# One expert block's bias row fetched and spread a block ahead, and the first two bias banks written at another place in ScalarE's program

**Profiler page.** One profiled execution on the slowest core, in us unless ns is written; L12 is line 12 of the kernel. 1 busy time (PEld: TensorE's weight loads), 2 busy tenths in 40 slices (PEclk: granted clock), 3 DMA queues, 4 the chain that ended last, 5 costly groups with the idle time before them and its releaser, 6 DMA issues.

```text
span 2064.2 us, 26261 instructions
## 1 busy us (share of the span) xinstructions
PE 2018.9 (98%) x9156; PEld 1601.7 (78%) x9156; DVE 1539.6 (75%) x1433; ACT 1189.2 (58%) x1182; POOL 494.7 (24%) x246
## 2 busy tenths in 40 slices
PE   8999999999999999999999999989999999999998
PEld 4865478888888888888888888858888878888887
DVE  5987499999999999999999999985684443333333
ACT  3132277878787878787878788854115632221222
POOL 0005325353434343434343434300000000000000
PEclk9999999999999999999999999999999999999999
DMA  6232599999999999999999999941131213222321
GB/s 228 92 143 89 207 394 407 392 397 378 392 381 391 382 389 380 385 377 390 382 386 386 385 385 383 386 150 69 63 107 70 82 41 113 102 102 83 121 82 41
DMA packets 79078, 521.92 MB, mean 253 GB/s; under 512 B 10368, under 2 KB 10896, under 8 KB 22160
## 3 DMA queue, kind: packets, MB, share of 16 engines
q1 hardware_dynamic: 66560, 484.14, 59.1%
q0 software_dynamic: 8912, 29.57, 5.7%
q10 hardware_dynamic: 3552, 7.46, 1.1%
HBM read 500.53 MB, written 18.60 MB: 251 GB/s over the span
## 4 chain that ended last, share of the span: by engine, by line
PE 84%; issue 5%; POOL 4%; DVE 3%; ACT 2%; DMA 2%; SPq 0%; POOLq 0%; DVEq 0%; ACTq 0%
PE bank L1141 24%; PE bank L1143 23%; PE bank L1142 23%; PE bank L1133 4%; POOL room L600 3%; PE bank L1482 1%; PE bank L1150 1%; ACT bank L842 1%; PE bank L1290 1%; DMA ring<-in_wmoe 1%; PE bank L1330 1%; PE bank L1179 1%; PE bank L1561 1%; PE bank L1542 1%; PE bank L1577 1%
## 5 line engine op out<-in xcount | busy, mean ns | idle before, releaser
L1897 DVE TENSOR_TENSOR ring_r<-ring,room_r 128x2048 fp32r<-128x2048 f32 x384 | 862.5, 2286 | 80.4 <-ACT room_r L774 80.4
L774 ACT ACTIVATE room_r<-ring 128x2048 fp32r<-128x2048 f32 x384 | 724.2, 1911 | 39.3 <-PE bank L1143 34.8
L1142 PE MATMUL bank<-ring_r,room_r 128*128 128x512 f32 x1744 | 679.2, 389 | 0.0
L1141 PE MATMUL bank<-room_r 128*128 128x512 f32 x1576 | 628.9, 399 | 15.8 <-ACT bank L842 13.0
L1143 PE MATMUL bank<-room_r 128*128 128x512 f32 x1568 | 611.8, 390 | 0.0
L1142 PEld LDWEIGHTS bank<-ring_r,room_r 128*128 128x128 f32 x1744 | 327.9, 188 | 66.9 <-issue 3.1
L1141 PEld LDWEIGHTS bank<-room_r 128*128 128x128 f32 x1576 | 295.9, 188 | 88.5 <-issue 29.2
L1143 PEld LDWEIGHTS bank<-room_r 128*128 128x128 f32 x1568 | 294.3, 188 | 63.0
L1141 PE MATMUL bank<-room_r,ring_r 128*128 128x512 f32 x520 | 203.5, 391 | 1.8 <-DVE ring_r L2059 0.9
L1143 PE MATMUL bank<-room_r,ring_r 128*128 128x512 f32 x512 | 199.3, 389 | 0.0
L604 POOL COPY idx_row<-places 96x1 uint32 (+1 forms) x32 | 106.9, 3340 | 267.3 <-DMA sum_rows<-room,idx_row 267.3
(11 more groups left out here) (292 smaller groups left out, 2290.0 us busy)
## 6 DMA issues: line engine op xcount, KB each, us to landing
ring<-in_wmoe SPq DMA_DIRECT2D x384, 1024.0 KB, 10.7
ring<-in_wf SPq DMA_DIRECT2D x33, 1024.0 KB, 4.8
ring<-in_wd SPq DMA_DIRECT2D x7, 2048.0 KB, 9.4
ring<-in_wp SPq DMA_DIRECT2D x14, 1024.0 KB, 4.8
ring<-in_wo SPq DMA_DIRECT2D x2, 2048.0 KB, 8.7
ring<-in_wd SPq DMA_DIRECT2D x2, 1024.0 KB, 9.3
room<-in_xtok ACTq DMA_DIRECT2D x1, 2048.0 KB, 12.6
h_rows<-room POOLq DMA_DIRECT2D x4, 512.0 KB, 3.0
```

The lines of the kernel that those rows point to most:

```text
L774: act.activation(w_hi[pair(first, s_)], raw_w[ORDER[s_]], ACT.Copy)\
L1141: pe.matmul(out, x_hi, w_hi, start=start, stop=False, skip_group_check=True)
L1142: pe.matmul(out, x_hi, w_lo, start=False, stop=False, skip_group_check=True)
L1897: dve.tensor_tensor(w_lo[i], raw_w[i], w_hi[pair(first, s_)].bitcast(F32), ALU.subtract)\
```

**Timings so far.**

| what | value |
|---|---|
| median of three executions | 2065.71 us (2065.46 to 2068.47) |
| span of the profiled execution | 2064.2 us |
| TensorE matmul, busy | 2018.9 us, 98% |
| TensorE weight load, busy | 1601.7 us, 78% |
| VectorE, busy | 1539.6 us, 75% |
| ScalarE, busy | 1189.2 us, 58% |
| GpSimd, busy | 494.7 us, 24% |
| granted TensorE clock | nine tenths or more in every slice |
| chain that ended last | TensorE 84%, issue 5%, GpSimd 4%, VectorE 3% |
| of it, GpSimd's line 600 | 3% of the span |

**Task.**

```python
def moe_ffn(h, router_w, router_b, w_gate_up, b_gate_up, w_down, b_down):
    ...
    def expert_block(args):
        xb, e = args
        gu = xb @ w_gate_up[e] + b_gate_up[e]
        gate, up = jnp.split(gu, 2, axis=-1)
        gate = jnp.minimum(gate, SWIGLU_LIMIT)
        up = jnp.clip(up, -SWIGLU_LIMIT, SWIGLU_LIMIT)
        act = (up + 1.0) * gate * jax.nn.sigmoid(SWIGLU_ALPHA * gate)
        return act @ w_down[e] + b_down[e]
    ...

    ffn = moe_ffn(h, router_w[i], router_b[i], w_gate_up[i], b_gate_up[i], w_down[i], b_down[i])
    ple = jax.nn.sigmoid(h @ ple_w_gate[i]) * (p[i] @ ple_w_proj[i])
    x = layer_norm(DEEPNORM_ALPHA * h + ffn + ple, ln2_g[i], ln2_b[i])
```

**Patch.** The bias row of block b + 1 is loaded while block b's weights are queued (after piece 3), not at the head of block b + 1's loads. GpSimd spreads it in block b, after the gather for block b + 1 and once both bias writes of block b are through, ahead of the output of block b - 1; it waits for its own spread. ScalarE writes the bias of block b's banks 0 and 1 one place earlier, ahead of the split of the second piece, and waits for the activations of block b - 1's first half instead of for the low part of the gathered rows. Before the loop, each engine reads the block counts before the last embedding gate, and ScalarE writes block 0's first two bias banks ahead of that gate's evacuation. VectorE has one wait more after the loop.

```diff
             def block_loads(b, first):
...
-                if not first:
-                    sp.wait_ge(s["bias_spread"], b)
-                sp.dma_start(bias_row, a["bgu"][bass.ts(expert, 1), :]).then_inc(s["bias_in"], 16)
+                if first:
+                    sp.dma_start(bias_row, a["bgu"][bass.ts(expert, 1), :]).then_inc(s["bias_in"], 16)
                 for i in range(PIECES):
...
+                    if i == (PIECES - 1 if first else 3):
+                        following = sp.value_load(meta[0:1, bass.ds(b + 1, 1)], min_val=0, max_val=E - 1)
+                        sp.wait_ge(s["bias_spread"], b + 1)
+                        sp.dma_start(bias_row, a["bgu"][bass.ts(following, 1), :]).then_inc(s["bias_in"], 16)
...
                 pool.partition_broadcast(bias_wide, bias_row).then_inc(s["bias_spread"], 1)
+                wait_counted("bias_spread", b + 1)
...
             def block_pool(b, first):
                 wait_counted("rows_in", b * 16 + 16)
-                if not first:
-                    spread_bias(b, first)
                 wait_counted("xt_ready", b + 1)
                 gather(b + 1)
+                wait_counted("rows_in", b * 16 + 32)
+                spread_bias(b + 1)
                 if not first:
                     rows_out(b - 1)
...
             def seeds(b, c, first=False):
                 if c == 0:
                     act.wait_ge(s["bias_spread"], b + 1)
                     if first:
                         act.wait_ge(s["bdn_done"], 5)
                     else:
-                        act.wait_ge(s["x_lo"], b + 1)
+                        act.wait_ge(s["act_ready"], b * CHUNKS - 1)
...
             for g in range(2 * TT):
                 if g == 2 * TT - 1:
+                    act.wait_ge(s["meta_ready"], 3)
+                    T = act.value_load(...)
+                    last = act.value_load(...)
                     act.wait_ge(s["pleg_ready"], 2 * TT)
                     gathered_hi(0)
+                    seeds(0, 0, True)
                 ple_gate(g)
...
-            seeds(0, 0, True)
             for s_ in (1, 4, 5):
                 split_hi(0, s_, True)
...
                 split_hi(b, 0)
                 sigmoids(b - 1, 1)
                 gathered_hi(b)
+                seeds(b, 0)
                 split_hi(b, 1)
-                seeds(b, 0)
                 split_hi(b, 2)
...
```

More of the change, by code:

```diff
@@ L593, in gather, with spread_bias @@
                     .then_inc(s["rows_in"], 16)
-            def spread_bias(b, first):
+            def spread_bias(b, first=False):
                 wait_counted("bias_in", b * 16 + 16)
@@ L794, in gathered_hi, with seeds @@
                 ins.then_inc(s["x_hi"], 1)
+            def seeds(b, c, first=False):
+                if c == 0:
+                    act.wait_ge(s["bias_spread"], b + 1)
+                    if first:
+                        act.wait_ge(s["bdn_done"], 5)
+                    else:
+                        act.wait_ge(s["act_ready"], b * CHUNKS - 1)
+                elif first:
+                    act.wait_ge(s["bdn_done"], 7)
+                else:
+                    act.wait_ge(s["act_ready"], b * CHUNKS)
+                for h in range(2):
+                    q = 2 * c + h
+                    ins = act.activation(bank[q][:, :], bias_wide[:, q * 512:(q + 1) * 512], ACT.Identity if h else ACT.Copy,
+                                         **(dict(bias=ones[:, 0:1]) if h else {}))
+                ins.then_inc(s["seeded"], 1)
             for g in range(2 * TT):
                 if g == 2 * TT - 1:
+                    act.wait_ge(s["meta_ready"], 3)
+                    T = act.value_load(meta[0:1, META_T:META_T + 1], min_val=LEAST_BLOCKS, max_val=BLOCKS)
+                    last = act.value_load(meta[0:1, META_LAST:META_LAST + 1], min_val=LEAST_BLOCKS - 1, max_val=BLOCKS - 1)
                     act.wait_ge(s["pleg_ready"], 2 * TT)
                     gathered_hi(0)
+                    seeds(0, 0, True)
                 ple_gate(g)
@@ L809, in _ @@
                     act.activation(bdn_parts, bdn, ACT.Copy).then_inc(s["bdn_parts"], 1)
-            act.wait_ge(s["meta_ready"], 3)
-            T = act.value_load(meta[0:1, META_T:META_T + 1], min_val=LEAST_BLOCKS, max_val=BLOCKS)
-            last = act.value_load(meta[0:1, META_LAST:META_LAST + 1], min_val=LEAST_BLOCKS - 1, max_val=BLOCKS - 1)
             def sigmoids(b, c):
@@ L1313, in _ @@
                 else:
+                    pe.wait_ge(s["meta_ready"], 3)
+                    T = pe.value_load(meta[0:1, META_T:META_T + 1], min_val=LEAST_BLOCKS, max_val=BLOCKS)
+                    last = pe.value_load(meta[0:1, META_LAST:META_LAST + 1], min_val=LEAST_BLOCKS - 1, max_val=BLOCKS - 1)
                     ple_gate(g)
@@ L1319, in _ @@
                 bias_down(2 * g - 7)
-            pe.wait_ge(s["meta_ready"], 3)
-            T = pe.value_load(meta[0:1, META_T:META_T + 1], min_val=LEAST_BLOCKS, max_val=BLOCKS)
-            last = pe.value_load(meta[0:1, META_LAST:META_LAST + 1], min_val=LEAST_BLOCKS - 1, max_val=BLOCKS - 1)
             pe.wait_ge(s["ple_parts"], 2 * TT - 1)
@@ L1926, in _ @@
                 if g == 2 * TT - 1:
+                    dve.wait_ge(s["meta_ready"], 3)
+                    T = dve.value_load(meta[0:1, META_T:META_T + 1], min_val=LEAST_BLOCKS, max_val=BLOCKS)
+                    last = dve.value_load(meta[0:1, META_LAST:META_LAST + 1], min_val=LEAST_BLOCKS - 1, max_val=BLOCKS - 1)
                     gathered_lo(0)
@@ L1932, in _ @@
                 biased(2 * g - 7)
-            dve.wait_ge(s["meta_ready"], 3)
-            T = dve.value_load(meta[0:1, META_T:META_T + 1], min_val=LEAST_BLOCKS, max_val=BLOCKS)
-            last = dve.value_load(meta[0:1, META_LAST:META_LAST + 1], min_val=LEAST_BLOCKS - 1, max_val=BLOCKS - 1)
             def turned_lo(b, c):
@@ L2084, in _ @@
             step.mark(dve.memset(AT, 0.0))
+            dve.wait_ge(s["bias_spread"], T + 1)
             for j in range(4):
```

**Outcome.** Slower: a run takes 0.59% more time than it did.

The changed kernel took 2078.53 us (median of 4, 2077.61 to 2080.73) beside 2066.07 us for the kernel before: a ratio of 1.0059, 95% interval 1.0045 to 1.0074. The forecast was 2054 us, so the sign was wrong. The profiled executions have spans of 2075.7 us and 2064.2 us, both at a granted clock of 0.997 or more.

What follows compares the result with a forecast made beforehand. TensorE was taken as the limit in the expert loop. Savings of 10.6 us at 31 block starts and 1.2 at the head, 11.8 us together, led to 2054 us, with 2047 to 2063 in 8 of 10 cases.

Steps and rivals of the forecast that it cites:

- The bias write leaves TensorE's path: At each block's start in the expert loop: TensorE no longer waits for ScalarE's bias write, 10.6 us at 31 blocks.
- the loop's branch: At the block boundary: branch and restart of TensorE's queue may keep some of the 0.47 us lost there.
- 0.34 us a block, 10.6 us in all: At the start of 31 blocks: TensorE's wait for the bias write, counted as saved, 0.34 us each, 10.6 us.
- The head is worth 1.2 us: Loop's head: TensorE waited 2.44 us, but the second piece's split comes only about 1.2 us earlier, so 1.2 counted.
- What then ends last is the low part of the gathered rows, over 2 us early: Block's start: with spread and bias write gone, these rows end last, at 942.04, over 2 us before TensorE asks.
- The spread beside VectorE's long subtractions could slow it: In the loop: GpSimd's 2.3 us spread now runs beside VectorE's subtractions, could slow it and make the weights late.
- the way to the other side: VectorE loses about 0.5 us in 31 blocks, boundary keeps 0.34: about 2080 us; slower by over 0.2%, chance 0.06.

**Why the prediction was wrong.**

The main cause is that the spread of the bias row, 2.3 us of GpSimd, was moved from beside VectorE's reads of PSUM to beside VectorE's subtraction of the fifth weight piece, which has two inputs in SBUF. The two don't run together: the subtraction took 3.5 us instead of 2.3, and TensorE, which needs that piece with 0.45 us to spare, lost 0.95 us per block, more than the 0.57 that the change saved at the block's start. With the spread cut to 16 columns, and all else of the change kept, the kernel took 2047.18 us against 2078.53 with the change whole and 2065.82 before.

- *The bias write leaves TensorE's path.* Right. The 10.6 us of waiting in 31 blocks are gone, and the loop's branch keeps none of it: the matmuls stay 0.23 us apart across it. The earlier spread does that alone: with ScalarE's bias write put back behind the second split, TensorE waited for it in one block, 1.3 us.
- *That is worth 0.34 us a block, 10.6 us in all, and 11.8 us with the head.* Mis-sized. The waits' view leaves out a modelled matmul end and the slower restart; by the starts of the matmuls the loss was 0.57 us a block, 17.7 us in 31. The kernel with the spread cut to 16 columns gained 18.6 us on the one before, with the head in it.
- *The head is worth 1.2 us.* About right: the loop's second piece began 1.05 us earlier.
- *What then ends last is the low part of the gathered rows, over 2 us early.* This is the step that failed. It looked only at the wait in front of the block's first piece. The fifth piece, 11 us further on, had 0.45 us to spare, and the sum put at nothing what the moved spread would do to it: VectorE's subtraction grew by 1.24 us and TensorE lost about 0.95 in every block but the first.
- *The spread beside VectorE's long subtractions could slow it.* It was named as the way to the other side, with 0.5 us a block and 2080 us, at a chance of 0.06. The way was right and the chance far too low. That the measured time was only 1.5 us from it is luck in part: it had the start of a block unchanged and 0.5 us lost, where the runs show 0.57 gained there and 0.95 lost.

Rivals fell. That ScalarE's new order made the pieces late: with its bias write put back behind the second split the kernel took 2079.19 us and waited 20.9 us for the fifth piece, nearly as with the whole change (20.6). That the spread costs the same wherever it runs: started beside the activations, it left the subtractions at 2.29 us at most and the two activations that read PSUM at 0.68; the kernel took 2078.32 us, as the one activation with two inputs in SBUF went from 0.69 to 2.01 us and TensorE waited 18.2 us for it. With the spread behind the activations it took 2072.33 us: VectorE had begun first, the spread took 10.9 us in such a block, and with it ScalarE's bias write and the second piece came late.

The Trainium skill, in SBUF — State Buffer, section Who interferes with whom, says that GpSimd and VectorE share a pair of ports under an exclusive lock, that a VectorE instruction with two SBUF inputs contends with a GpSimd instruction that reads SBUF while one with a single SBUF input outside the two-port modes does not, and that whoever issues first has the pair for the whole instruction. The traces agree on which instructions meet: 2.01 us for the activation with two SBUF inputs beside 0.68 for those with one or none. They agree that the second is held: 3.52 us for the subtraction that came second, 10.89 us for the spread that came second. They differ on for how long: that spread, begun at 933.94, was held not for the one subtraction in progress but for four, and for a read of PSUM of 0.55 us between them, until 942.5 us (its end, 944.83, less the 2.3 us of a free spread). The port itself no trace shows.

Why the kernel before did not pay: its index copy on GpSimd, ahead of the spread, was itself held until VectorE's subtractions ended, and so set the spread down beside reads of PSUM. Its timeline on GpSimd and VectorE:

```profile
937.64 3.51 POOL L604 COPY idx_row<-places 96x1 uint32 x1 [8.59 <-DMA sum_rows<-room,idx_row]
941.11 0.18 POOL L605 COPY gate_cur<-places 96x1 f32 x1
...
936.63 4.48 DVE L1897 TENSOR_TENSOR ring_r<-ring,room_r 128x2048 fp32r<-128x2048 f32 x2
941.97 0.68 DVE L1950 TENSOR_SCALAR room<-bank 96x512 f32<-96x512 f32 x1
```

The copy of 96 words lasted 3.51 us and ended within 0.1 us of the subtractions (941.11); the spread took 941.26 to 943.56, beside the gathered rows' low part and the activations. That the copy was held is read from this coincidence; the copy was not run by itself.

What stays open is whether the full spread can be kept at a place where it costs nothing in every block. Three were tried, 2078.53, 2078.32 and 2072.33 us, against 2047.18 with 16 columns. In the last of the three (the spread behind the activations) it did cost nothing in 11 of the 31 blocks: from transposes to transposes they took 34.15 to 34.25 us, against 34.17 with 16 columns. In one of them the spread ran mostly while VectorE stood idle ahead of the block's first piece, and the block took 34.25 us (timeline):

```profile
974.22 3.14 POOL L604 PARTITION_BROADCAST room<-room  x1 [9.39 <-DMA room<-h_rows,idx_tok]
...
977.18 2.29 DVE L1904 TENSOR_TENSOR ring_r<-ring,room_r 128x2048 fp32r<-128x2048 f32 x1 [2.00 <-ACT room_r L782]
```

No run held the spread there in all blocks. Spreading the row in two halves, the first beside VectorE's idle time ahead of the fourth piece, was not tried.

**What to carry to other kernels.**

When an instruction is moved off a critical path, read what the other engines do at the place where it will land. Here the spread landed where GpSimd was idle, and what it held back (1.24 us of VectorE, at a piece with 0.45 to spare) cost more than taking it off the path gained. List the slack of each piece that the limiting engine takes in turn, not only of the one behind the old wait. A loss at a wait is the distance between the starts of the matmuls around it less their usual distance, not the idle time in the waits' view (0.57 us against 0.34 here).

**What the runs showed of the hardware beyond that.**

GpSimd's spans have such holds in them: a 16-column spread took 0.29 us alone and up to 1.16 us where it met VectorE's subtractions, one copy of 96 words took 0.17 us and another of the same size, in the same block of the changed kernel, 5.61. Two spreads back to back did not keep VectorE out for both: it came in between and each held the next, which cost 1.86 us a block where a first spread had cost 1.01 (31.35 us over 31 blocks).
